# A chunked state-space stage rewritten: decay exponents by ScalarE from broadcast running sums, results by channel, skip as a diagonal product

## The diff under test

The running sums are formed once, during the first projections (`sum_up`, `token_sums`), turned so that a row is a chunk and head, and stored to DRAM (`a_rows`, 64 KB). In the state space SyncE loads them back broadcast over all partitions (1 MB for each chunk, and 512 KB more in the layout by channel, for the growth of the past), GpSimd writes a large value where the token is not causal, and ScalarE takes exp with scale -1 and the negative running sum as bias, one head at a time. TensorE no longer makes exponents. The results within a chunk and from the past come out by channel; the skip is a product with a diagonal matrix that opens each accumulation. VectorE gates, and multiplies the decays by C times B straight from PSUM; GpSimd sums the squares. The chunk is read from `xbc` without a copy. The loops are written out, the first chunk has no part from the past, the last none for the state. The loads for the next stage are issued after the second chunk, and the clearing of semaphores with its barrier moves ahead of the state space. The diff is cut; the lines taken out of the state space stand in the listing above.

```diff
+    def sum_up(self, pe, ps, tri, ones):
+        pe.wait_ge(self.vec, 6)
+        flat = self.a_tok[:, :, :].rearrange("p t h -> p (t h)")
+        pe.matmul(ps[:, 6, 0:P], tri, flat, start=True, stop=True)
+        pe.matmul(ps[:, 6, P:2 * P], ones, flat, start=True, stop=True).then_inc(self.summed, 1)
+    def turn_rows(self, pe, ps, ident):
+        pe.wait_ge(self.vec, 8)
+        pe.transpose(ps[:, 7, 0:P], self.neg_cs[:, :, :].rearrange("p t h -> p (t h)"), ident).then_inc(self.rows_turned, 1)
...
+    def token_sums(self, dve, ps):
+        dve.wait_ge(self.summed, 1)
+        dve.tensor_scalar(self.neg_cs[:, :, :].rearrange("p t h -> p (t h)"), ps[:, 6, 0:P], -1.0, None, ALU.mult).then_inc(self.vec, 1)
+        dve.tensor_copy(self.a_total[:, :, :].rearrange("p t h -> p (t h)"), ps[:, 6, P:2 * P]).then_inc(self.vec, 1)
+        dve.wait_ge(self.rows_turned, 1)
+        dve.tensor_copy(self.cs_rows[:, :], ps[:, 7, 0:P]).then_inc(self.vec, 1)
...
+                if b == 6 * RING:
+                    decays.store_rows(sp)
...
+                if n == 3 * RING - 1:
+                    decays.sum_up(pe, ps, c.tri[:, :], c.ones[:, :])
+                if n == 4 * RING - 1:
+                    decays.turn_rows(pe, ps, c.ident[:, :])
...
+            def load_rows(n):
+                s = n % RING
+                if n >= RING:
+                    sp.wait_ge(decay_done, 4 * (n - RING) + 4)
+                sp.dma_start(row_sums[:, s, :, :].rearrange("p h l -> p (h l)"),
+                             a_rows[n:n + 1].rearrange("a h l -> a (h l)").to_broadcast([P, H * P])).then_inc(rows_loaded[s], DMA)
+            def load_grow(n):
+                s = n % RING
...
+                heads = a_rows[n:n + 1].rearrange("a (b two) l -> two a b l", two=2)
                 for half in range(2):
...
+                    sp.dma_start(grow[half * HP:(half + 1) * HP, s, :, :],
+                                 heads[half].to_broadcast([HP, XB, P])).then_inc(grow_loaded[s], DMA)
...
+            for n in range(CHUNKS):
+                load_rows(n)
+                if n > 0:
+                    load_grow(n)
+                load_z(n)
+                if n == 1:
+                    load_next(sp)
...
+            def mask_rows(n):
+                s = n % RING
+                pool.wait_ge(rows_loaded[s], DMA * (n // RING + 1))
+                for q in range(4):
+                    heads = slice(q * QUARTER, (q + 1) * QUARTER)
+                    pool.affine_select(out=row_sums[:, s, heads, :], in_=row_sums[:, s, heads, :], compare_op=ALU.is_ge,
+                                       fill=-MASKED, base=0, pattern=[[0, QUARTER], [1, P]],
+                                       channel_multiplier=-1).then_inc(masked, 1)
+            mask_rows(0)
+            pool.tensor_tensor(skip_diag[:, :, :], spread(c.ident[:, :], [P, XB, P], 1), spread(d_col[:, :], [P, XB, P], 2),
+                               ALU.mult).then_inc(diag_done, 1)
+            def scale_state(n):
+                pool.wait_ge(state_done, n)
+                pool.wait_ge(past_ready, n)
+                pool.tensor_tensor(state[:, :, :], state[:, :, :], per_head(chunk_decay, n), ALU.mult).then_inc(state_scaled, 1)
+            def sum_squares(n):
+                pool.wait_ge(gated_squared, n + 1)
...
+            def decays(n):
+                s = n % RING
+                if n >= RING:
+                    act.wait_ge(y_ready, n - RING + 1)
+                for h in range(H):
+                    if h % QUARTER == 0:
+                        act.wait_ge(masked, 4 * n + h // QUARTER + 1)
+                    ins = act.activation(decay[:, s, h, :], row_sums[:, s, h, :], ACT.Exp, bias=neg_cs[:, n, h:h + 1], scale=-1.0)
+                    if h % QUARTER == QUARTER - 1:
+                        ins.then_inc(decay_done, 1)
+            def grown(n):
...
+                act.activation(grow[:, s, :, :], grow[:, s, :, :], ACT.Exp, scale=-1.0).then_inc(grow_done, 1)
+            def b_tokens(n):
...
+                act.activation(b_tok[:, s, :, :].rearrange("p g d -> p (g d)"), ps[:, 1, 0:GROUPS * P], ACT.Copy).then_inc(b_done, 1)
...
+            def scale_x(n):
+                s = n % RING
                 dve.wait_ge(x_turned, n + 1)
+                if n >= RING:
+                    dve.wait_ge(y_ready, n - RING + 1)
+                last = dve.tensor_tensor(x_dt[:, s, :, :], x_tok, per_head(dt_tok, n), ALU.mult)
+                if n < CHUNKS - 1:
+                    if n >= RING:
+                        dve.wait_ge(gain_ready, n - RING + 1)
+                    last = dve.tensor_tensor(x_end[:, s, :, :], x_tok, per_head(dt_to_end, n), ALU.mult)
+                last.then_inc(x_scaled, 1)
...
+            def weigh(n):
+                s = n % RING
+                dve.wait_ge(cb_ready, n + 1)
                 for q in range(4):
+                    dve.wait_ge(decay_done, 4 * n + q + 1)
                     heads = slice(q * QUARTER, (q + 1) * QUARTER)
                     dve.tensor_tensor(decay[:, s, heads, :], decay[:, s, heads, :],
...
+                                      spread(cb[:, q * GROUPS // 4, :], [P, QUARTER, P], 1), ALU.mult).then_inc(m_done, 1)
...
+            def scale_past(n):
...
+                dve.tensor_tensor(y_past[:, :, :].rearrange("p b l -> p (b l)"), past,
+                                  grow[:, s, :, :].rearrange("p b l -> p (b l)"), ALU.mult).then_inc(past_scaled, 1)
+            def add_state(n):
...
+                flat = state[:, :, :].rearrange("p h d -> p (h d)")
+                if n == 0:
+                    dve.tensor_copy(flat, past).then_inc(state_done, 1)
+                else:
+                    dve.wait_ge(state_scaled, n)
+                    dve.tensor_tensor(flat, past, flat, ALU.add).then_inc(state_done, 1)
+            def gate(n):
+                s = n % RING
+                dve.wait_ge(y_ready, n + 1)
+                if n > 0:
+                    dve.wait_ge(past_scaled, n)
+                    dve.tensor_tensor(y_sum, y_sum, y_past[:, :, :].rearrange("p b l -> p (b l)"), ALU.add).then_inc(y_added, 1)
+                    dve.wait_ge(y_added, n)
+                dve.wait_ge(z_loaded[s], DMA * (n // RING + 1))
+                dve.tensor_tensor(gated[:, :, chunk(n)], y_sum.rearrange("p (b l) -> p b l", b=XB), z_chunk[:, s, :, :],
+                                  ALU.mult).then_inc(gated_done, 1)
...
+            scale_x(0)
+            weigh(0)
+            for n in range(CHUNKS):
+                if n > 0:
+                    scale_past(n)
+                if n + 1 < CHUNKS:
+                    scale_x(n + 1)
+                    add_state(n)
+                    weigh(n + 1)
+                gate(n)
...
-                    pe.matmul(ps[:, (q + 1) % 2, :], c.tri_after[:, :],
-                              a_spread[:, s, q * QUARTER:(q + 1) * QUARTER, :].rearrange("p h l -> p (h l)"),
-                              start=True, stop=True).then_inc(seg_done, 1)
...
+            def products_of_b(n):
...
+                    last = pe.matmul(ps[:, 0, g * P:(g + 1) * P], xbc[:, XB + g, chunk(n)], xbc[:, XB + GROUPS + g, chunk(n)],
+                                     start=True, stop=True)
+                last.then_inc(cb_ready, 1)
...
+                        last = pe.transpose(ps[:, 1, g * P:(g + 1) * P], xbc[:, XB + g, chunk(n)], c.ident[:, :])
...
+            def from_past(n):
...
+                    last = pe.matmul(ps[:, 6 + b // 4, (b % 4) * P:(b % 4 + 1) * P], state[:, 2 * b:2 * b + 2, :].rearrange("p h d -> p (h d)"),
+                                     xbc[:, XB + GROUPS + b * GROUPS // XB, chunk(n)], start=True, stop=True)
+                last.then_inc(past_ready, 1)
+            def state_gain(n):
+                s = n % RING
...
+                    last = pe.matmul(ps[:, 6 + g, :], b_tok[:, s, g, :], x_end[:, s, heads, :].rearrange("p h d -> p (h d)"),
+                                     start=True, stop=True)
                 last.then_inc(gain_ready, 1)
+            def within(n):
...
                 for b in range(XB):
+                    bank, cols = 4 + b // 4, slice((b % 4) * P, (b % 4 + 1) * P)
+                    pe.matmul(ps[:, bank, cols], skip_diag[:, b, :], xbc[:, b, chunk(n)], start=True, stop=False)
+                    if 2 * b % QUARTER == 0:
+                        pe.wait_ge(m_done, 4 * n + 2 * b // QUARTER + 1)
+                    for half in range(2):
+                        h = 2 * b + half
+                        last = pe.matmul(ps[half * HP:(half + 1) * HP, bank, cols], x_dt[:, s, h, :], decay[:, s, h, :],
+                                         start=False, stop=True)
+                last.then_inc(y_ready, 1)
+            products_of_b(0)
+            turn_x(0)
+            for n in range(CHUNKS):
+                if n > 0:
+                    from_past(n)
+                if n + 1 < CHUNKS:
+                    products_of_b(n + 1)
```

(193 more changed lines are left out.)

149 lines of the change are left out of this document (56 added, 93 removed).

## The computation

```python
x = xh * dt[..., None]
a_cs = cumsum(dt * A)                       # running sum within a chunk, per head
seg = a_cs[..., :, None] - a_cs[..., None, :]
decay = exp(where(causal, seg, -inf))       # [l, s] per head
m = einsum("bclgn,bcsgn->bcgls", Cc, Bc)[:, :, :, None] * decay
y_diag = m @ x                              # within the chunk
chunk_states = einsum(Bc, exp(a_cs[..., -1:] - a_cs), x)
state = state * exp(a_cs[..., -1]) + chunk_states      # from chunk to chunk
y_off = einsum(Cc, prev_state, exp(a_cs))              # from the past
y = y_diag + y_off + xh * d_skip
y_ssd = rmsnorm(y * silu(z), ssd_norm_g)
```

## Where the time went without the edit

| | before |
| --- | --- |
| median of 3 runs | 1923.06 us |
| the profiled execution's own time | 1928.23 us |
| span of the profile | 1926.4 us |
| TensorE matmul busy | 1668.2 us (87%) |
| VectorE busy | 1108.5 us (58%) |
| ScalarE busy | 866.3 us (45%) |
| GpSimd busy | 410.5 us (21%) |
| mean granted clock of TensorE | 0.931 |

### Profiler output for the unedited kernel

The page is one execution under the profiler, slowest core; times in us unless marked ns, Lnnn a source line. Parts: engine busy times, 40 slices in busy tenths (PEclk is TensorE's granted clock), DMA queues, the critical chain, the costliest instruction groups (busy, mean ns, idle before and its releaser), DMA issues. The chain is left out here.

```text
span 1926.4 us, 20195 instructions
## 1 busy us (share of the span) xinstructions
PE 1668.2 (87%) x7766; PEld 1337.1 (69%) x7766; DVE 1108.5 (58%) x1038; ACT 866.3 (45%) x928; POOL 410.5 (21%) x235
## 2 busy tenths in 40 slices
PE   6999997889888998677799889649999999999950
PEld 5788886767677786444478668548888888888840
DVE  5100013555555565588653243379998888888836
ACT  5221113545454332222231132147887777777833
POOL 2122124222230421454333100011111111111100
PEclk9999998999989999787799989769999999999985
DMA  4222311000111210110323142369999999999935
GB/s 144 88 96 91 99 55 25 24 20 22 44 45 33 55 44 11 27 29 22 91 87 100 62 145 87 136 219 361 384 388 378 378 375 378 373 374 378 367 127 220
DMA packets 197672, 307.29 MB, mean 160 GB/s; under 512 B 28480, under 2 KB 98112, under 8 KB 197584
## 3 DMA queue, kind: packets, MB, share of 16 engines
q1 hardware_dynamic: 184336, 274.61, 41.1%
q0 software_dynamic: 9216, 16.80, 2.3%
q10 hardware_dynamic: 4032, 14.68, 1.9%
HBM read 285.03 MB, written 37.78 MB: 168 GB/s over the span
## 5 line engine op out<-in xcount | busy, mean ns | idle before, releaser
L2270 DVE TENSOR_TENSOR weights_lo<-weights_raw,weights_hi 128x2048 fp32r<-128x2048 f32 x192 | 436.4, 2291 | 70.2 <-ACT weights_hi L2211 67.4
L2211 ACT ACTIVATE weights_hi<-weights_raw 128x2048 fp32r<-128x2048 f32 x192 | 366.0, 1920 | 132.2 <-DMA weights_raw<-in_w 75.3
L249 PE MATMUL ps<-h_hi,w_hi 128*128 128x512 f32 x768 | 312.8, 407 | 1.2 <-PEq L692 1.2
L249 PE MATMUL ps<-h_lo,w_hi 128*128 128x512 f32 x768 | 307.8, 401 | 0.0
L249 PE MATMUL ps<-h_hi,w_lo 128*128 128x512 f32 x768 | 306.9, 400 | 0.0
L409 POOL TENSOR_TENSOR w_lo<-w_raw,w_hi 128x1024 fp32r<-128x1024 f32 x48 | 117.1, 2440 | 386.0 <-ACT w_hi L405 385.5
L249 PEld LDWEIGHTS ps<-h_hi,w_lo 128*128 128x128 f32 x768 | 146.8, 191 | 36.1
L249 PEld LDWEIGHTS ps<-h_hi,w_hi 128*128 128x128 f32 x768 | 147.4, 192 | 33.6 <-issue 1.3
L249 PEld LDWEIGHTS ps<-h_lo,w_hi 128*128 128x128 f32 x768 | 147.2, 192 | 31.8
L2339 PE MATMUL ps<-weights_hi,x_hi 128*128 128x512 f32 x512 | 161.7, 397 | 0.0
L2339 PE MATMUL ps<-weights_lo,x_hi 128*128 128x512 f32 x512 | 158.9, 392 | 0.0
(11 more groups left out here) (312 smaller groups left out, 2920.8 us busy)
## 6 DMA issues: line engine op xcount, KB each, us to landing
weights_raw<-in_w SPq DMA_DIRECT2D x384, 512.0 KB, 7.0
w_raw<-in_w_in SPq DMA_DIRECT2D x48, 512.0 KB, 3.9
gate<-gate_rows SPq DMA_DIRECT2D x16, 512.0 KB, 4.2
y_tile<-y_rows SPq DMA_DIRECT2D x8, 1024.0 KB, 8.0
gate_rows<-stage ACTq DMA_DIRECT2D x10, 512.0 KB, 2.6
x_all<-in_x SPq DMA_DIRECT2D x8, 512.0 KB, 7.1
silu_z<-stage ACTq DMA_DIRECT2D x8, 512.0 KB, 2.6
z_chunk<-silu_z SPq DMA_DIRECT2D x8, 512.0 KB, 4.1
```

The lines of the kernel that those rows point to most:

```text
L249: ins = pe.matmul(out[n], a, b[n], start=opens, stop=closes)
L2211: act.activation(weights.hi[:, s, :, :], weights.raw[:, r, :, :], ACT.Copy).then_inc(w_hi_done[s], 1)
L2270: dve.tensor_tensor(weights.lo[:, s, :, :], weights.raw[:, r, :, :], weights.hi[:, s, :, :].bitcast(F32), ALU.subtract).then_inc(w_lo_done ...
```

## Measured

Run time went down by 4.1%.

The kernel after takes 1844.48 us (median of 4 runs, 1843.7 to 1846.56) beside 1923.94 us of the kernel before in the same rounds: ratio 0.9593, 95% interval 0.958 to 0.9607, 79.5 us less. The forecast was 1862 us, 1848 to 1880: the direction was right, the time lies 3.5 us under the range. The profiled execution has a span of 1844.8 us, 81.6 less than before.

A forecast was written before the change was run, and what follows sets the result against it. VectorE bounds the old state space, TensorE the new: 116 us with six periods of 13.3, plus 6 for waits, makes 122 in place of 184; early sums and barrier cost 1. 1923 less 61 is 1862 us, range 1848 to 1880.

The forecast's parts named there:

- VectorE paces the old stage, and its work halves: State space: VectorE bounds the old chunk, busy 18.4 of 21 us, and has 9.8 us a chunk after the change.
- TensorE bounds the new chunk: Steady chunk of the new state space: TensorE's products sum to 12.5 us and set a period of 13.3 us with handovers.
- handovers to VectorE: Steady chunk: VectorE's work fits behind TensorE's 12.5 us save some handovers, 0.8 us, giving 13.3 us.
- Six microseconds for waits on the broadcast rows: State space: 6 us added to 116 for waits on the broadcast rows, above all beside the next stage's weights.
- The strongest way to the other side: State space: loads pace the stage at 24 us a chunk, ending at 1945 us; slower was given 0.03.
- The start and the end: State space: 14 us until first decays, 6 for first chunk within, 9 for last chunk, 7 for gate, squares and sums.
- Outside the stage: Outside the state space: early sums and moved barrier cost about 1 us; everything behind the stage moves up.

## Looking back

### Why the prediction was right in direction and wrong in size

**The main cause.** The kernel before was paced in its state space by VectorE, whose four products of decay and C times B had both operands in SBUF and took turns with GpSimd: 2,328 ns at the median in place of 676 alone, 9.4 of 20.7 us a chunk, and TensorE had to wait behind them. The new kernel ended these turns: its products take 680 ns, and a steady chunk 11.87 us. With only those products of the old kernel changed to read C times B from PSUM, the chunk fell to 13.45 us and the kernel from 1922.8 to 1876.9 us: 45.9 us, over half of the 79.5 us that the whole change brought. A second part, loading the skip's 16 numbers ahead of the stage, took 12.5 us off alone, 8.9 of them in the stage; both together took 56.1. The remaining 22 us (from 1866.7 to 1844.5 us), 18 of them in the stage, came with the rest of the rewrite, which was not split further. The Trainium skill, "SBUF — State Buffer", section "Who interferes with whom", says that "a DVE instruction with two SBUF inputs contends with a GpSimd instruction that reads SBUF", and that the one that comes first holds the shared port for its whole length. The traces agree: with one operand in PSUM every product took 676 to 689 ns, also right beside a busy GpSimd; with two in SBUF it took up to 4,094 ns, about one a_spread operation of GpSimd, and 685 at the median in the new order, where GpSimd is mostly at rest.

**VectorE paces the old stage, and its work halves: right.** Forecast 9.8 us a chunk after the change, measured 9.4. The prediction set the 1,995 ns of the old product against operations with one operand in PSUM, and expected 0.62 us for it there; it measured 0.68. That the old product pays for GpSimd's turns, and not for its operand's place, it didn't say: with C times B copied back to SBUF in the new kernel the stage was only 0.5 us longer (the kernel 3.4 us), since GpSimd is idle at that time. The price was right for the place where it was used, the reason was incomplete.

**TensorE bounds the new chunk: nearly right, but over-priced.** The prediction summed TensorE's products to 12.5 us and added 0.8 us a chunk for handovers to VectorE. In the one steady chunk without a wait TensorE needed 11.45 us: the past 1.9 us (forecast 2.2), C times B and transposes 1.6 (2.0), state gain 1.8 (1.9), skip and heads together 6.2 (6.4). A record of 128 columns in a long row of them came every 0.118 us (16 in 1.89 us), not 0.13 to 0.15 as read from short groups. In the other five chunks TensorE waited for VectorE, which gates one chunk and scales the past of the next, and they took 11.87 us: the handovers cost 0.42 us, not 0.8. So not TensorE alone but a chain over VectorE and back paced them, by a hair. With the transposes doubled, 0.87 us more work, TensorE never waited, and the chunk took 12.21 us. Six steady chunks came to 70.8 us (793.3 to 864.2) where 80 had been forecast.

**Six microseconds for waits on the broadcast rows: wrong, none on the path.** GpSimd did wait for the rows, but a chunk and more ahead of their use. The waits of the steady part after, 793 to 864 us (us in total, times, longest):

```profile
POOL row_sums L1283 <- DMA row_sums<-a_rows: 36.6, 6, 12.1
ACT decay L1324 <- PE ps L1482: 18.1, 4, 4.9
ACT decay L1324 <- POOL row_sums L1283: 12.7, 2, 7.8
...
PE ps L1464 <- DVE y_past L1388: 1.7, 5, 0.5
```

Of all this TensorE feels 1.7 us, and none through the rows. A row load of 1 MB landed in 6.6 us at the median, in a chunk of 11.9 us. The strongest way to the other side, loads that pace the stage at 24 us a chunk, priced 2 MB at 5.6 us for each 512 KB one after the other; the chunk's loads together took 0.62 of the DMA engines' time.

**The start and the end: the sum nearly right, the path of the start not.** 14 us until the first decays are ready were forecast, from load, mask, exp and product one after the other, and then at once the first chunk's part within. The decays were ready sooner: VectorE's first product ended 7.8 us into the stage, the fourth at 11.2. But TensorE began the part within only at 17.1 us. It does the next chunk's C times B, transposes and state gain first, and these could not start before the fourth product (a wait of 7.9 us) and took 5.9 us, for which the sum had no term. The first chunk's part within took 6.2 us (6 forecast), the last chunk 9.0 (9), gate, squares and sums 6.3 (7). Of the 11.7 us that GpSimd waited in the old start for a small load, which the prediction didn't see, 8.5 were on the path; it didn't need them, as it summed the new stage afresh.

**Outside the stage: wrong sign, and the gain there is in part scatter.** The early sums and the moved barrier were forecast to cost 1 us. The stage started 1.0 us sooner than before, and the time from the start of the merge to the first work of routing fell from 281.0 to 277.8 us, 1.15 of it where the barrier had stood. The rest, with 3.1 us more in the experts, lies in code that is the same. The old kernel with the skip loaded early, whose barrier stands where it was, took the same 277.8 us over these stages, and with C times B in PSUM as well 276.0; the new kernel with doubled transposes took 280.6. So these microseconds can't be credited to the change; why they differ stays open, and the move of the barrier alone was not tried.

The steps that failed are terms of the sum. The steady chunk was priced at 13.3 us and took 11.8: TensorE's products at 12.5 us against 11.45, read from short groups of records, and the handovers at 0.8 against 0.42. That is 9 us over six chunks. The allowance of 6 us for waits on the rows had no row behind it, and none of it was on the path. Less 3 us for the longer start, the stage came out 12 us shorter than forecast (110 us, not 122). The forecast and the result lie 17.5 us apart by the medians; the other 5 or so came from outside the stage (8 in the profiled executions). Nearly all errors fell to the same side, so a range that reached 14 us below the forecast didn't hold it.

### What to carry to other kernels

Where a mean duration is far above the shortest instance of the same line, look for what runs beside it. An operation of VectorE with two SBUF operands beside a busy GpSimd is better priced at its shortest plus GpSimd's own: an estimate of 0.68 + 1.90 = 2.6 us and 0.68 + 3.61 = 4.3 us, where 2.4 and 4.1 were measured. Moving one operand to PSUM cured it in the old order, and in the new one GpSimd was out of the way at that time and the operand's place hardly counted: one cure is enough. Curing it also raised TensorE's granted clock from 0.83 to 1.00 over a chunk, which a sum of durations read at the old clock misses. Price no wait as a lump: name the chain across engines that would be longer than the bounding engine's own sum, and add it up. Here the chain from the products within a chunk over three operations of VectorE to the state gain was 3.89 us against 3.46 of TensorE's own work in between, and that 0.42 us a chunk was all there was to add.

### What the runs showed of the hardware that was not expected

The cost of the turns falls on both sides: GpSimd's scaling of the state took 2,236 ns before and 1,903 with the products out of its way. They hit small operations as well: two of VectorE's with 128 columns, 0.29 us each with GpSimd at rest, took 2.73 and 3.24 us once a_spread was filled at the same time. Two loads of a few numbers, spread over 64 partitions each as single elements, landed 7.8 and 12.0 us after their issue, and 7.8 and 12.4 when issued early in the program; a broadcast of 1 MB in whole rows landed in 6.6 us at the median (4.9 to 10.3). And ScalarE takes 16 exps of 128 by 128 from SBUF with a bias each in 4.78 us, 0.3 us apiece, as against 0.6 us for one of 128 by 512 from PSUM without: a quarter of the size at half the price.
